# A two-block transformer kernel on one core: the first attention's queries and keys and the spatial gate's weights are turned in 32x32 blocks and by transfers

### What does this kernel compute?

```python
h = rms_norm(x, ln1_g); z = h @ w_in                  # 1024 -> 6656 columns
u, v = split(gelu(z_a)); v = layer_norm(v)            # spatial gate
y_a = (u * (einsum("gts,bcsgd->bctgd", tril(sg_w), v) + sg_b)) @ w_a_out
y_b = silu(layer_norm(conv31(p * sigmoid(g_lin)))) @ w_b_out
q, k, vv = split(z_c)                                 # 8 heads of 64
q, k = rms_norm(q, q_norm_g), rms_norm(k, k_norm_g)   # per head
y_c = stick_breaking_attention(q, k, vv) @ w_c_out    # scores q @ k.T by head
x = x + (sum of gates * y) @ w_out
x = x + (silu(conv3(h2 @ w_up) gate) * val) @ w_down
# second block: recurrent branch and windowed attention, final norm
```

### Which lines change?

Queries and keys no longer pass through TensorE. ScalarE's root moves from n = 12 to n = 11. VectorE multiplies q's tiles in n = 12 and k's in n = 13, and behind each product turns the tile in place in its 32x32 blocks (`dve.transpose`), 8 turns of 128x512. SyncE stores each turned tensor into a scratch tensor in memory (QKROW) with four transfers of 32 partitions each, which put every 32-word run at its channel-major place, and reads it back into QKT with one transfer; q's stores stand ahead of weight transfer 10, k's stores and both loads behind it and ahead of transfer 11. ScalarE's eight `qkt_copies` scale QKT in place and wait for the loads. SGW is loaded by four transfers whose 32-word runs already put the blocks at their turned places; VectorE turns it in its blocks with one operation of 128x1024 in n = 14 and multiplies it with MINC there. TensorE's 32 and 8 transposes go; its wait for the drains of VATT (`DR_B`) moves to the first scores and the gate's matmuls. GpSimd's clearing of RS waits for the stores.

```diff
+        QKROW = [nc.dram_tensor(f"qk_channel_major{i}", [W, SEQ], F32, kind="Internal").ap()
+                 for i in range(2)]
@@ SyncE
+            def qk_store(i):
+                for a in range(4):
+                    sp.dma_start(QKROW[i].rearrange("(b j) (t a i) -> a j t b i", j=32, a=4, i=32)[a],
+                                 QK[32 * a:32 * a + 32, i].rearrange("p t (b i) -> p t b i", i=32))\
+                      .then_inc(qk_out[i], 16)
+            def qk_load(i):
+                sp.wait_ge(qk_out[i], 64)
+                if i == 0:
+                    sp.wait_ge(xscr_out, 16)
+                sp.dma_start(QKT[:, i], QKROW[i].rearrange("(c p) s -> p c s", p=P))\
+                  .then_inc(qkt_in[i], 16)
...
+                if p == U_B // 2 + 2:
+                    sp.wait_ge(qk_turned, TT)
+                    qk_store(0)
                 sp.dma_start(STAGE[:, p % 2, :].rearrange("p (k c) -> p k c", k=kd, c=ncol), src)\
                   .then_inc(landed[p % 2], 16)
+                if p == U_B // 2 + 2:
+                    sp.wait_ge(qk_turned, 2 * TT)
+                    qk_store(1)
+                    qk_load(0)
+                    qk_load(1)
                 if p == 2:
-                    sp.dma_start(SGW[:], sg_w[0].rearrange("g t s -> t g s")).then_inc(sgw_in, 16)
+                    for a in range(4):
+                        sp.dma_start(SGW[32 * a:32 * a + 32].rearrange("p g (b j) -> p g b j", j=32),
+                                     sg_w[0].rearrange("g (b i) (a j) -> a i g b j", i=32, j=32)[a])\
+                          .then_inc(sgw_in, 16)
@@ GpSimd
-            pool.wait_ge(qkt_t, 8)
+            pool.wait_ge(qk_out[0], 64)
+            pool.wait_ge(qk_out[1], 64)
             pool.memset(RS[:], 0.0).then_inc(rs_clear, 1)
@@ ScalarE
-                if n == U_B - 4:
+                if n == U_B - 5:
                     act.wait_ge(qk_ms, 1)
...
             def qkt_copies(j):
+                act.wait_ge(qkt_in[j], 16)
                 for c in range(KW):
-                    act.wait_ge(qkt_t, 4 * j + c + 1)
-                    act.activation(QKT[:, j, c, :], PS[:, (2, 3, 4, 5, 6, 7, 2, 3)[4 * j + c], :],
-                                   ACT.Copy, scale=col(V_QKG + j)).then_inc(qkt_ready, 1)
-            act.wait_ge(xscr_out, 16)
+                    act.activation(QKT[:, j, c, :], QKT[:, j, c, :], ACT.Copy,
+                                   scale=col(V_QKG + j)).then_inc(qkt_ready, 1)
@@ VectorE
-                if n == U_B - 3:
-                    dve.wait_ge(qk_rt, 1)
-                    link(dve.reciprocal(ssq, ssq))
-                    for i in range(2):
-                        for tt in range(TT):
...
+                if n in (U_B - 4, U_B - 3):
+                    i = n - U_B + 4
+                    if i == 0:
+                        dve.wait_ge(qk_rt, 1)
+                        link(dve.reciprocal(ssq, ssq))
+                    for tt in range(TT):
...
+                        if tt:
+                            dve.wait_ge(qk_ready, 4 * i + tt)
+                            dve.transpose(QK[:, i, tt - 1, :], QK[:, i, tt - 1, :])\
+                               .then_inc(qk_turned, 1)
+                    dve.wait_ge(qk_ready, 4 * i + TT)
+                    dve.transpose(QK[:, i, TT - 1, :], QK[:, i, TT - 1, :]).then_inc(qk_turned, 1)
+                if n == U_B - 2:
+                    dve.wait_ge(sgw_in, 64)
+                    sgw = SGW[:].rearrange("p g t -> p (g t)")
+                    dve.transpose(sgw, sgw).then_inc(sgw_turned, 1)
+                    dve.wait_ge(sgw_turned, 1)
+                    dve.tensor_tensor(WT[:], SGW[:], MINC[:].unsqueeze(1).broadcast_to([P, 8, P]),
+                                      ALU.mult).then_inc(wt_ready, 1)
...
-                if i == 1:
-                    for q in range(2):
-                        dve.wait_ge(wt_t, q + 1)
-                        dve.tensor_tensor(WT[:, 4 * q:4 * q + 4, :],
-                                          PS[:, 6 + q, :].rearrange("p (g t) -> p g t", t=P),
...
@@ TensorE
                 else:
                     pe.wait_ge(qkt_ready, 8)
+                    pe.wait_ge(drained, DR_B)
...
-                if i == 0:
-                    pe.wait_ge(drained, DR_B)
-                    for j in range(2):
-                        pe.wait_ge(qk_ready, 4 * j + 4)
-                        for c in range(KW):
...
-                if i == 1:
-                    pe.wait_ge(sgw_in, 16)
-                    pe.wait_ge(qkt_ready, 6)
-                    for q in range(2):
-                        for g in range(4):
-                            last = tr(PS[:, 6 + q, g * P:(g + 1) * P], SGW[:, 4 * q + g, :])
-                        last.then_inc(wt_t, 1)
                 stick_pe(i)
                 if i == 2:
-                    pe.wait_ge(wt_ready, 2)
+                    pe.wait_ge(wt_ready, 1)
                     pe.wait_ge(vn_ready, TT)
+                    pe.wait_ge(drained, DR_B)
```

More of the change, by code:

```diff
@@ L287, in program @@
         vec_t, vec_ready = sem("vec_t"), sem("vec_ready")
-        wt_t, wt_ready = sem("wt_t"), sem("wt_ready")
+        sgw_turned, wt_ready = sem("sgw_turned"), sem("wt_ready")
         xh_ready, xl_ready, sq_ready = sem("xh_ready"), sem("xl_ready"), sem("sq_ready")
@@ L293, in program @@
                                                  sem("qk_rt"), sem("qk_ready"))
-        qkt_t, qkt_ready = sem("qkt_t"), sem("qkt_ready")
+        qk_turned, qkt_ready = sem("qk_turned"), sem("qkt_ready")
+        qk_out, qkt_in = [sem("q_out"), sem("k_out")], [sem("qt_in"), sem("kt_in")]
         vg_ready, vg_var, vg_sd, vn_ready = (sem("vg_ready"), sem("vg_var"), sem("vg_sd"),
@@ L1133, in _ @@
                     dve.tensor_scalar(ssq, ssq, 1.0 / DH, EPS, ALU.mult, ALU.add).then_inc(qk_ms, 1)
-                if n == U_B - 3:
-                    dve.wait_ge(qk_rt, 1)
-                    link(dve.reciprocal(ssq, ssq))
-                    for i in range(2):
-                        for tt in range(TT):
[L1140 to L1144, removed]
+                if n in (U_B - 4, U_B - 3):
[4 more added lines that the diff above has]
+                    for tt in range(TT):
+                        c = S_QKS + 8 * (4 * i + tt)
+                        v = QK[:, i, tt, :].rearrange("p (h d) -> p h d", d=DH)
+                        dve.tensor_tensor(v, v, SMALL[:, c:c + 8].unsqueeze(2)
+                                          .broadcast_to([P, HEADS, DH]), ALU.mult)\
+                           .then_inc(qk_ready, 1)
+                        if tt:
[11 more added lines that the diff above has]
+                                      ALU.mult).then_inc(wt_ready, 1)
                 if n == U_B + 3:
@@ L1256, in _ @@
                     gate_norm(2 * i + 1)
-                if i == 1:
-                    for q in range(2):
-                        dve.wait_ge(wt_t, q + 1)
-                        dve.tensor_tensor(WT[:, 4 * q:4 * q + 4, :],
-                                          PS[:, 6 + q, :].rearrange("p (g t) -> p g t", t=P),
-                                          MINC[:].unsqueeze(1).broadcast_to([P, 4, P]), ALU.mult)\
-                           .then_inc(wt_ready, 1)
                 lo(U_B + i + 4)
```

### What did one profiled run look like?

One profiled execution on the slowest core, in us unless ns is written; L12 is line 12 of the kernel. 1 busy time (PEld: TensorE's weight loads), 2 busy tenths in 40 slices (PEclk: granted clock), 3 DMA queues, 4 the chain that ended last, 5 costly groups with the idle time before them and its releaser, 6 DMA issues.

```text
span 1306.4 us, 15673 instructions
## 1 busy us (share of the span) xinstructions
PE 1292.2 (99%) x5999; PEld 1042.2 (80%) x5999; DVE 842.0 (64%) x1114; ACT 608.1 (47%) x890; POOL 85.3 (7%) x68
## 2 busy tenths in 40 slices
PE   9999999999999999999999999999999999999997
PEld 7888777888788888888888888887877777778886
DVE  6458899899867776666675335435378878544534
ACT  6234467232354443333333224413389899544233
POOL 0000222000000200000000003100012220000000
PEclk9999999999999999999999999999999999999999
DMA  8421112422322222222322222422322122214311
GB/s 301 133 97 65 65 65 65 161 93 83 115 77 84 97 97 97 96 96 96 96 96 97 98 96 97 161 97 97 97 70 92 65 81 71 92 65 162 97 65 65
DMA packets 98860, 128.74 MB, mean 99 GB/s; under 512 B 3017, under 2 KB 80753, under 8 KB 98289
## 3 DMA queue, kind: packets, MB, share of 16 engines
q1 hardware_dynamic: 98784, 127.93, 29.4%
q10 hardware_dynamic: 16, 0.00, 0.0%
HBM read 121.63 MB, written 6.29 MB: 98 GB/s over the span
## 4 chain that ended last, share of the span: by engine, by line
PE 91%; DVE 5%; ACT 2%; DMA 1%; issue 1%; SPq 0%; ACTq 0%; DVEq 0%
PE PS L1711 88%; PE PS L1778 3%; DVE WL L1040 1%; ACT WH L590 1%; DMA STAGE<-in_w_in 1%; DMA XTOK<-in_x 1%; DVE QK L1142 0%; DVE CACC L1195 0%; DVE RS L1236 0%; DVE MERG L1311 0%; DVE TMPY L1307 0%; DVE VATT L1124 0%; DVE UC L1572 0%; DVE VSG L1124 0%; ACT BT L677 0%
## 5 line engine op out<-in xcount | busy, mean ns | idle before, releaser
L590 ACT ACTIVATE WH<-STAGE 128x1024 fp32r<-128x1024 f32 x214 | 226.2, 1059 | 495.8 <-PE PS L1711 480.6
L1040 DVE TENSOR_TENSOR WL<-STAGE,WH 128x1024 fp32r<-128x1024 f32 x214 | 280.3, 1312 | 217.2 <-ACT WH L590 216.6
L1711 PE MATMUL PS<-XH,WH 128*128 128x512 f32 x960 | 381.8, 398 | 0.0
L1711 PE MATMUL PS<-XH,WL 128*128 128x512 f32 x960 | 374.0, 390 | 0.0
L1711 PE MATMUL PS<-XL,WH 128*128 128x512 f32 x960 | 373.8, 389 | 0.0
L1711 PEld LDWEIGHTS PS<-XH,WH 128*128 128x128 f32 x960 | 180.3, 188 | 41.9 <-issue 4.6
L1711 PEld LDWEIGHTS PS<-XL,WH 128*128 128x128 f32 x960 | 180.3, 188 | 38.4 <-issue 2.4
L1711 PEld LDWEIGHTS PS<-XH,WL 128*128 128x128 f32 x960 | 180.2, 188 | 38.2
L1711 PE MATMUL PS<-WH,XH 128*128 128x512 f32 x224 | 87.9, 392 | 0.1
L1711 PE MATMUL PS<-WH,XL 128*128 128x512 f32 x224 | 87.2, 389 | 0.0
L1711 PE MATMUL PS<-WL,XH 128*128 128x512 f32 x224 | 87.2, 389 | 0.0
(11 more groups left out here) (300 smaller groups left out, 1829.7 us busy)
## 6 DMA issues: line engine op xcount, KB each, us to landing
STAGE<-in_w_in SPq DMA_DIRECT2D x52, 1024.0 KB, 5.0
STAGE<-in_w_up SPq DMA_DIRECT2D x22, 1024.0 KB, 5.1
STAGE<-in_w_down SPq DMA_DIRECT2D x11, 1024.0 KB, 4.9
STAGE<-in_w_out SPq DMA_DIRECT2D x4, 1024.0 KB, 5.1
STAGE<-in_w_rnn_out SPq DMA_DIRECT2D x4, 1024.0 KB, 5.0
STAGE<-in_w_attn_out SPq DMA_DIRECT2D x4, 1024.0 KB, 5.0
STAGE<-in_w_o SPq DMA_DIRECT2D x4, 1024.0 KB, 5.0
XTOK<-in_x SPq DMA_DIRECT2D x4, 512.0 KB, 7.1
```

Source lines behind the costliest of these rows:

```text
L590: act.activation(ring(WH, n), staged(n), ACT.Copy).then_inc(hi_done, 1)
L1040: dve.tensor_tensor(ring(WL, n), staged(n), ring(WH, n).bitcast(F32), ALU.subtract)\
L1711: return pe.matmul(out_, lhsT, rhs, start=start, stop=stop, skip_group_check=True)
```

### What were the times without the change?

| | us |
|---|---|
| median of 3 runs | 1308.17 |
| lowest and highest of them | 1307.89, 1308.62 |
| the profiled execution | 1308.16 |
| its span, first to last instruction in the profile | 1306.4 |
| TensorE busy | 1292.2 (99%) |
| VectorE busy | 842.0 (64%) |
| ScalarE busy | 608.1 (47%) |
| GpSimd busy | 85.3 (7%) |

### What was expected?

TensorE, holding 91% of the chain that ended last, was taken to bound the kernel. The later first scores (+17.9 us) and the clock (2) made 19.9 on 1308.2: 1328 us, range 1311 to 1348.

### Did it help?

| | before | after |
|---|---|---|
| median, us | 1308.26 (4 runs) | 1322.43 (4 runs) |
| lowest and highest, us | 1307.89, 1308.62 | 1320.73, 1324.86 |
| the profiled execution, us | 1308.16 | 1323.74 |
| its span, us | 1306.4 | 1322.0 |

What follows compares the result with a forecast made beforehand.

Steps and rivals of the forecast that it cites:

- a wait at unit 4: Sign of being wrong: TensorE waiting at unit 4 near the start, because of SGW's load.
- short packets denser than 80 a microsecond and engine: Sign of being wrong on the DMA engines, pointing to the rivals of cheap or free pieces.
- the place of the longest wait: Sign of being right: TensorE's longest wait is for ScalarE's QKT copies ahead of the first scores, some 23 us from 112.
- What is removed, 4.9 us: TensorE's turns of QK (3.95 us) and SGW (0.97) go; first scores could start at 112.0, not 117.01.
- VectorE: Block turns at 0.62 us each ahead of the stores: q turned at 93.5, k at 100.3, statistics about 2.1 us later.
- The pieces, 25 ns, T = 12.8 us: q's and k's stores: 512 pieces of 128 bytes per engine at 25 ns, 12.8 us for each tensor.
- SyncE's queue: Stores, transfer 10 and loads work in order; QKT ready at 134.9, or 109.3 + 2T, delaying the first scores 17.9 us.
- Behind the stall, 0: After the first scores: the gate's late root and sigmoids are ready about when TensorE needs them, 0 (ends 0 and 2).
- The clock, 2 us: After idling 23 us ahead of the scores, TensorE works some 5 us at half pace: about 2 us (ends 0 and 3).
- SGW at the start, 0 (ends 0 and 2): SGW's load ahead of transfer 3 grows from 2.0 to 6.4 us; half-idle engines and 2.4 us of slack absorb it.
- Cheap pieces: Rival on the stores' price: 12.4 ns a piece, T = 6.3, scores +4.9 us, 1 for the clock: 1314; chance 0.16.
- Dear pieces: Rival on the stores' price: under 512 bytes costs a 512-byte piece twice, 62.8 ns, T = 32.2: 1367; chance 0.17.

Runs made afterwards that it cites:

- the kernel with the hidden road: The changed kernel with q's and k's turns, stores and loads earlier, SGW loaded behind transfer 5, VectorE and ScalarE reordered: 1304.58 us, ratio 0.9975 to the kernel before.
- the run with the copies first: The change with SGW's loads behind transfer 6, plus ScalarE's key copies ahead of the gate's root and unit 20's high part: 1322.01 us, ratio 1.0107.
- b3: The change with SGW's loads behind transfer 6, plus 125 unused identity turns on TensorE ahead of its wait for QKT: 1317.79 us, against 1318.57 without.
- b1: The change with SGW's loads behind transfer 6, plus weight transfer 10 issued behind k's stores and both loads: 1316.77 us, ratio 1.0073.
- v2: The changed kernel with q's and k's road earlier, SGW behind transfer 5, QKT copies ahead of the gate's root, gate's matmuls behind unit 19: 1311.49 us, ratio 1.0026.

### Why was the prediction right, and where it was not?

1328 was forecast, 1322.4 came, inside the range of 1311 to 1348. Direction and place were right; that the size is near is luck, because errors went against each other: the pieces were priced 14.4 us too dear (2 x 7.2), while 4.8 us of held issues and crowded engines ahead of the scores and 4.3 us at the start were left out. Of the prediction's own signs of being wrong two came, a wait at unit 4 and short packets denser than 80 a microsecond and engine (91); of its signs of being right, the place of the longest wait and the 0.6 us of a block turn came, but that wait was 13.3 us and not 23, and transfer 11 left at 118.66 and not after 124. By its steps:

- *What is removed, 4.9 us.* Right: unit 17's last matmul started at 116.05, that is 111.7 without the start's 4.3 us, and the kernel with the hidden road starts its scores at 112.03.
- *VectorE.* Right: 0.62 us a block turn, q turned at 97.6 and k at 104.2, less 4.3 is 93.3 and 99.9 against 93.5 and 100.3. The gate's statistics were late by 1.6 us (2.1 forecast) and held nobody up.
- *The pieces, 25 ns, T = 12.8 us.* The term that was mis-sized: 11.0 ns, T = 5.6, below even the cheap rival's 12.4. The row chosen had engines that were 52% busy: 23.9 ns was how often a piece came, not what it cost; the prediction saw the 52% and still took its price from there. The row's own busy time, 12.4 ns, was the better price.
- *SyncE's queue.* The step that failed: it let the queue work in order and gave its issues no time. By the prediction's formula, 109.3 + 2T, T = 5.6 gives 120.5, and with the start's 4.3 the scores would start at 124.8. They started at 129.7. Followed through the transfers: q's pieces began at 100.1 (forecast 95.7, shifted 100.0); the bulk of transfer 10 was through at about 109.4 (108.4 due), and k's pieces ended at about 117.2 (114.0 due), with the empty stretch of 110.8 to 112.6 among them; the load of q, behind them, was there at 122.18 where 117.4 was due. These 4.8 us are what the held issues and the crowded engines added, 3.2 of them by the end of k's pieces; how they divide between the two is not shown. From there ScalarE's 7.5 us are the 7.4 that were forecast.
- *Behind the stall, 0.* Right for the gate: the wait for BT is 0.9 us, as before. How thin that was shows in the run with the copies first.
- *The clock, 2 us.* Right in kind: TensorE came out of idleness at half pace, at a granted clock of 0.50. Where it acts it cost 3.0 us, the upper end of what was given. At the end about 1 us of it could be had back (b3). Why the row of the start that it was worked out from the earlier trace rows reads 1.00 at half pace is not shown.
- *SGW at the start, 0 (ends 0 and 2).* Wrong, 4.3 us. The argument counted what the half-idle engines could take; it was not they that were short (their share over 24 to 28 us is 0.18), but SyncE, held for 6.38 us ahead of transfer 3. The slack of 2.4 us that it names was there and was used up: 5.5 us of delay gave a wait of 2.8.
- *The rivals.* Cheap pieces had nearly the right price (12.4 ns against 11.0) and would still have given too short a time, 1314, for want of the two held queues. Dear pieces: the Trainium skill, DMA: Bandwidth & Descriptors, section Specifications, has the engine read, modify and write below 512 bytes. The trace does not bear a price from that out: 128-byte stores ran at 11.0 ns, a third of the 31.4 of the larger pieces, which were loads, and the measurement decides. Whether the engine reads and modifies within these 11.0 ns no run shows.

In short: of 19.9 us forecast, the QKT wait was put 9.5 too long (22.9 against 13.4), the start 4.3 and the clock 1.0 too short, which leaves the 15.7 of the balance.

### What carries over to other kernels?

A transfer cut into many small pieces was paid twice here: on the DMA engines by its pieces, and on the issuing queue, which was held for 4.6 to 10.4 us, so look first at what stands behind it in that queue and when that is needed. Work taken off the bounding engine only helps once the longer road is started so early that its end lies ahead of the consumer: in the fastest kernel here k's stores left 19 us ahead of the scores. The same pieces gave +1.1% late and -0.25% early. And when an order is changed by hand, follow the engine's next waits too: two of the reorderings here took one wait away or shortened it and made another, and the clock fell besides with each of the idle stretches of 2.3 to 13.6 us that were looked at.

### What did the runs show of the hardware?

- 128-byte stores from on-chip memory move at 11.0 ns a piece and engine, 1459 a microsecond over 16 engines, at some 180 to 200 GB/s.
- Issuing them holds SyncE: four transfers of 2048 pieces for 4.6 to 5.2 us with nothing right ahead of them, 6.5 us for k right behind q's (b1), 7.9 us for q right behind a megabyte of weights (v2) and 9.8 to 10.4 us for k behind q's pieces and a megabyte; SGW's four of 1024 for 6.4 to 7.3 us at the start and 4.9 to 5.2 us behind transfers 5 and 6. So the number of pieces alone does not set it. One issue was held 4.9 us, the last 1.2 of which with nearly empty engines. Four with long pieces still took 2.7 to 3.5 us. What the queue waits for in that time is open.
- VectorE's 32x32 block turn of float32 takes 0.62 us for 128x512 and 1.23 us for 128x1024.
- TensorE's granted clock read 0.61 and then 0.50 after the wait of 2.8 us at the start, 0.72 and 0.50 after one of 2.3 us ahead of BT; after the 13.3-us wait it read 0.50 until 6.3 us into the work that followed. With turns in place of the wait it stayed at 1.00 (b3).
